# Even mixer: latent products inside the projection, and both attentions as one pipeline of 32 two-map units

### Which function is being tuned?

```python
def even_mixer(x, w_in, ...):                      # x [512, 1024], w_in [1024, 1952]
    qa, ka, va, cq, ckv, kr = jnp.split(x @ w_in, EVEN_SPLITS, axis=-1)   # 512, 512, 512, 256, 128, 32
    lam = exp(sum(lam_q1 * lam_k1)) - exp(sum(lam_q2 * lam_k2)) + lambda_init
    a_out = diff_attention(...)                    # 4 heads, 2 maps each, d = 64, values 128 wide
    b_out = latent_attention(...)                  # 8 heads
    return jnp.concatenate([a_out, b_out], axis=-1) @ w_o

# diff_attention, per head (q and k roped on 16 of 64 elements):
    p = softmax(q_m @ k_m.T * d ** -0.5)           # m = 0, 1, [512, 512] in float32
    o = (p[0] - lam * p[1]) @ v
    o = rms_norm(o, subln_g) * (1.0 - lambda_init) # over the 128 elements of a head

# latent_attention:
    q = rms_norm(c_q, q_norm_g) @ w_uq             # [512, 256] @ [256, 8 * 96]
    kv = rms_norm(c_kv, kv_norm_g) @ w_ukv         # [512, 128] @ [128, 8 * 128]
    k_rope = apply_rope(k_r, cos, sin)             # 32 wide, shared by the 8 heads
    p = softmax((q_nope @ k_nope.T + q_rope @ k_rope.T) * 96 ** -0.5)
    o = p @ v                                      # v 64 wide
```

### Which lines change?

The order of the weight chunks becomes: latent columns, the queries of the differential attention, the latent weights, its keys, its values. The products of `MlaProj` become six pieces inside the projection in high and low parts, on the unnormed latents (their gains go into the weights, their root mean squares into the eviction). `Diff` and both `Mla` become one stage, `EvenMix`, of 32 units with two maps each: 16 of one differential head, 16 of two latent heads. In the differential units, one VectorE instruction combines the unnormed maps, and the norm over a head comes once for all heads. In the latent units, scores take three fp32r products in place of one in float32, GpSimd divides the weights by their sums, and the value product holds the values stationary, so that its result comes out transposed. The transposes of q, k and the mixed rows are spread over the units. `OutRoute` waits for each mixed block in place of the end of the stage. Left out below are memory layout, constants, and the evictions of the turned blocks.

```diff
-    w = A["even_w_in_2"][0]
-    for c in range(4):
-        out["even", c] = dram_chunk(w, 8, (512 * c, min(512, 1952 - 512 * c)))
     def mla(buf):
         a = buf[:, 0:1536].rearrange("p (k n) -> p k n", k=2)
         return [(a, A["even_w_uq_2"][0].rearrange("(k p) n -> p k n", p=128)),
                 (buf[:, 1536:2560], A["even_w_ukv_2"][0])]
-    out["mla",] = mla
+    w = A["even_w_in_2"][0]
+    for c in (3, 0, "mla", 1, 2):
+        if c == "mla":
+            out["mla",] = mla
+        else:
+            out["even", c] = dram_chunk(w, 8, (512 * c, min(512, 1952 - 512 * c)))
...
-        self.plan = [(job, kk) for job in self.jobs for kk in range(8)]
+        self.plan = [(job, kk) for job in self.jobs for kk in range(job.k)]
...
+        def part(p):
+            return lambda ps: ps.rearrange("p (h d) -> p h d", h=4)[:, :, 64 * p:64 * p + 64]
+        def plain(c, n, g, dst):
+            return Job("tok", n, ("even", c), hi, lo, g, **copies(dst))
+        jobs = [plain(3, 416, 0, lambda j: M.LC[:, j, :]), plain(0, 512, 1, lambda j: M.QK[:, j, 0:512])]
+        for i in range(2):
+            jobs.append(Job("tok", 384, ("mla",), lambda kk: M.LH[:, kk, :], lambda kk: M.LL[:, kk, :], 2 + i, gain=M.qg,
+                            k=2, at=384 * i, stride=768, **scaled(
+                                0, (lambda j, i=i: M.UQ[:, 2 * i:2 * i + 2, j, :],
+                                    lambda ps: ps.rearrange("p (q n) -> p q n", q=2)))))
+        for i in range(2):
+            jobs.append(Job("tok", 512, ("mla",), lambda kk: M.LH[:, 2, :], lambda kk: M.LL[:, 2, :], 4 + i, gain=M.kg,
+                            k=1, at=1536 + 512 * i, **scaled(
+                                1, (lambda j, i=i: M.KF[:, j, 4 * i:4 * i + 4, 0:64], part(0)),
+                                (lambda j, i=i: M.VB[:, j, 256 * i:256 * i + 256].rearrange("p (h d) -> p h d", h=4),
+                                 part(1)))))
+        jobs += [plain(1, 512, 6, lambda j: M.QK[:, j, 512:1024]), plain(2, 512, 7, lambda j: M.V[:, j, :])]
+        super().__init__(K, name, prev, jobs)
...
+    def ready(self, pe, job, kk):
+        if 2 <= job.group <= 5:
+            pe.wait_ge("ev_lo", 3)
+    def pe_beside(self, pe, i):
+        K, M, S = self.K, self.M, self.S
+        if 9 <= i < 13:
+            t = i - 9
+            pe.wait_any(self.BANKS, self.name, 0, t)
+            for k in range(3):
+                r = pe.e.transpose(K.bank[t][:, 128 * k:128 * k + 128], M.LC[:, t, 128 * k:128 * k + 128], K.ident)
+            r.then_inc(*S["ev_t"](t))
+        if i in (32, 33):
+            what = "kq"[i - 32]
+            self.out(pe, 6)
+            pe.wait_ge("ev_v", what, "roped")
+            for t in range(4):
+                c = 512 if i == 32 else 0
+                r = pe.e.transpose(K.bank[i - 32][:, 128 * t:128 * t + 128], M.QK[:, t, c:c + 128], K.ident)
+            r.then_inc(*S["em_t"]("even_mix", what, 0))
...
+        if i == 23:
+            dve.wait_ge("dn_mm", self.p0 + 21)
+            for g in (2, 3):
+                self.out(dve, g)
+            for p in range(4):
+                x = M.UQ[:, p].rearrange("p t (h d) -> p t h d", h=2)[:, :, :, 64:96]
+                ropes(dve, "ev_v", x, 16, M.r2, M.scratch[:, 384 * p:384 * p + 384], "uq", p)
+        if i == 25:
+            self.out(dve, 1)
+            ropes(dve, "ev_v", M.QK[:, :, 0:512].rearrange("p t (n d) -> p t n d", n=8), 8, K.rope, M.scratch, "q")
+        if i == 30:
+            self.out(dve, 6)
+            ropes(dve, "ev_v", M.QK[:, :, 512:1024].rearrange("p t (n d) -> p t n d", n=8), 8, K.rope, M.scratch[:, 768:],
+                  "k")
+        if i == 33:
+            dve.wait_ge("ev_k", "rope")
+            dve.wait_ge("em_t", "even_mix", "k", 0)
+            v.tensor_copy(M.heads[0][1], K.bank[0][:, :]).then_inc(*S["em_lo"]("even_mix", "k", 0))
...
+        for h in (1, 2, 3):
+            for i, what in enumerate("kq"):
+                self.due[4 * h - 3 + i] = (what, h)
+        for h in range(8):
+            for i, what in enumerate(("mk", "mq")):
+                self.due[11 + 2 * h + i] = (what, h)
+        for h in range(4):
+            self.due[27 + h] = ("x", h)
+        self.claims = [self.due[n] for n in sorted(self.due)]
...
+    def pe_turn(self, pe, key):
+        K, M, S, (what, h) = self.K, self.M, self.S, key
+        i = self.claims.index(key)
+        if i:
+            self.freed(pe, self.claims[i - 1])
+        if what == "x":
+            pe.wait_ge("em_v", self.name, "mixed", h)
...
+    def pe_scores(self, pe, n):
+        K, M, S, sid, (g, t) = self.K, self.M, self.S, self.name, divmod(n, 4)
+        qs = slice(128 * t, 128 * t + 128)
+        for m in range(2):
+            if n < 16:
+                pe.wait_ge("em_hi", sid, "q", g)
+                pe.wait_ge("em_lo", sid, "k", g)
+            else:
+                for what in ("mk", "mq"):
+                    pe.wait_ge("em_lo", sid, what, 2 * (g - 4) + m)
+            s = 2 * n + m
+            if s >= 3:
+                pe.wait_ge("at_exp", sid, s - 3)
+            bank = K.bank[s % 3][:, :]
+            if n < 16:
+                q, k = M.heads[g % 2]
+                rows = slice(64 * m, 64 * m + 64)
+                r = pe.e.matmul(bank, q[rows, qs], k[rows, :], start=True, stop=True)
+            else:
+                qh, ql, kh, kl = self.pair(2 * (g - 4) + m)
+                r = mm(pe.e, bank, [(qh[:, qs], kh), (qh[:, qs], kl), (ql[:, qs], kh)])
+            r.then_inc(*S["at_qk"](sid, s))
...
+        for j in range(4):
+            ks = slice(128 * j, 128 * j + 128)
+            if n < 16:
+                r = pe.e.matmul(o[:, c], self.tbuf(n, 0)[0][:, ks], M.V[:, j, 128 * g:128 * g + 128], start=j == 0,
+                                stop=j == 3)
+            else:
+                for m in range(2):
+                    h = 2 * (g - 4) + m
+                    r = pe.e.matmul(o[64 * m:64 * m + 64, c], M.VB[:, j, 64 * h:64 * h + 64],
+                                    self.tbuf(n, m)[0][:, ks], start=j == 0, stop=j == 3, skip_group_check=True)
+        r.then_inc(*S["at_pv"](sid, n))
...
+        for n in range(self.UNITS + 4):
+            if n in self.due:
+                self.pe_turn(pe, self.due[n])
+            if n < self.UNITS:
+                self.pe_scores(pe, n)
+            if 0 <= n - 2 < self.UNITS:
+                self.pe_weights(pe, n - 2)
+            if n >= 4:
+                self.pe_values(pe, n - 4)
...
+            for m in range(2) if n < self.UNITS else ():
+                s, (e, before) = 2 * n + m, self.ebuf(n, m)
+                act.wait_ge("at_max", sid, s)
+                if before is not None and before >= 0:
+                    act.wait_ge("at_turn", sid, before, self.maps(before)[-1])
+                act.e.activation(e, K.bank[s % 3][:, :], ACT.Exp, bias=self.negm(s),
+                                 accum_out=self.sums(s)).then_inc(*S["at_exp"](sid, s))
+            u = n - 2
+            if 0 <= u < self.UNITS:
+                dst, before = self.tbuf(u, 0)
+                act.wait_ge("at_turn", sid, u, 0)
+                if before is not None and before >= 0:
+                    act.wait_ge("at_pv", sid, before)
+                act.e.activation(dst, self.turned(u)[0][0][:, :], ACT.Copy).then_inc(*S["at_ev_a"](sid, u, 0))
...
+        for n in range(self.UNITS + 5):
+            if n < self.UNITS:
+                self.dve_maximum(dve, 2 * n)
+            if 1 <= n <= self.UNITS:
+                self.dve_sums(dve, n - 1)
+            if n < self.UNITS:
+                self.dve_maximum(dve, 2 * n + 1)
+            if 1 <= n <= 16:
+                (e0, _), (e1, _) = self.ebuf(n - 1, 0), self.ebuf(n - 1, 1)
+                v.scalar_tensor_tensor(e0, e1, M.c[:, n - 1:n], e0, MUL, ADD).then_inc(*S["em_c"](sid, n - 1))
+            if n in self.due:
+                self.dve_turned(dve, self.due[n])
+            u = n - 2
+            if 16 <= u < self.UNITS:
+                dst, before = self.tbuf(u, 1)
+                dve.wait_ge("at_turn", sid, u, 1)
+                if before is not None:
+                    dve.wait_ge("at_pv", sid, before)
+                v.tensor_copy(dst, self.turned(u)[1][0][:, :]).then_inc(*S["at_ev_v"](sid, u, 1))
...
+    def pool_divide(self, pool, n):
+        pool.wait_ge("em_r", self.name, n)
+        for m in range(2):
+            e = self.ebuf(n, m)[0]
+            pool.e.tensor_scalar(e, e, self.sums(2 * n + m), None, MUL).then_inc(*self.S["em_n"](self.name, n, m))
...
+    def enter(self, pe):
+        if self.source is None:
+            pe.wait_end(self.entered)
+    def ready(self, pe, job, kk):
+        if self.source is not None:
+            pe.wait_ge("em_lo", self.source.name, "x", kk)
...
-            hi, lo = K.block(K.HTo), K.block(M.lo)
-            before.follow = add(Dense, "even_proj", [
```

(154 more changed lines are left out.)

610 lines of the change are left out of this document (213 added, 397 removed).

### What does the profiler show before the change?

How to read it: one execution, slowest core, us unless ns; L and a number is a source line. 1 busy time by engine, 2 the same in 40 slices (tenths; PEclk the granted TensorE clock), 3 DMA queues, 4 the chain that set the end, 5 groups by cost and what they waited for, 6 DMA issues and landing times.

```text
span 3684.3 us, 42208 instructions
## 1 busy us (share of the span) xinstructions
PE 3347.5 (91%) x16628; PEld 2759.5 (75%) x16629; DVE 2258.8 (61%) x3567; ACT 1816.6 (49%) x2699; POOL 337.4 (9%) x278
## 2 busy tenths in 40 slices
PE   8989999999989999998769699999969878999996
PEld 7788777877788778777437577888858767888774
DVE  5655342436655343432644688888953667989886
ACT  3333342324323332422534377888832637888784
POOL 1101000001001000000000211111100211111110
PEclk9978999999988999999789799999979998999998
DMA  4110222212110222222001489898832327999885
GB/s 151 52 55 1 69 92 90 94 69 70 48 54 1 78 83 92 92 92 83 1 23 38 194 326 361 355 353 356 352 111 92 115 106 287 360 360 364 347 356 198
DMA packets 135162, 591.16 MB, mean 160 GB/s; under 512 B 29360, under 2 KB 35632, under 8 KB 110256
## 3 DMA queue, kind: packets, MB, share of 16 engines
q1 hardware_dynamic: 115664, 570.11, 40.1%
q0 software_dynamic: 19296, 18.30, 2.1%
HBM read 594.60 MB, written 44.04 MB: 173 GB/s over the span
## 4 chain that ended last, share of the span: by engine, by line
PE 77%; DVE 10%; DMA 7%; ACT 4%; issue 2%; SPq 0%; DVEq 0%; POOL 0%; ACTq 0%; POOLq 0%
PE ps L189 63%; DMA mem<-in_w_up 5%; PE ps L1779 3%; PE ps L3229 1%; PE ps L1122 1%; PE ps L1764 1%; DMA mem<-in_w_gate 1%; PE ps L1525 1%; PE ps L1765 1%; PE ps L1766 1%; PE ps L1734 1%; PE ps L536 1%; DVE r L3349 1%; ACT r L3294 1%; DVE r L545 1%
## 5 line engine op out<-in xcount | busy, mean ns | idle before, releaser
L189 PE MATMUL ps<-r,r 128*128 128x512 f32 (+4 forms) x10880 | 2557.7, 394 | 69.7 <-DVE r L2188 23.1
L189 PEld LDWEIGHTS ps<-r,r 128*128 128x128 f32 x10880 | 2020.6, 191 | 538.3 <-issue 65.9
L3349 DVE TENSOR_TENSOR r<-mem,r 128x1024 fp32r<-128x1024 f32 x768 | 902.7, 1221 | 133.9 <-ACT r L3294 128.0
L3294 ACT ACTIVATE r<-mem 128x1024 fp32r<-128x1024 f32 x768 | 788.7, 1061 | 226.2 <-PE ps L189 142.9
L686 ACT ACTIVATE r<-mem 128x512 fp32r<-128x512 f32 (+2 forms) x512 | 334.9, 661 | 917.5 <-PE ps L189 912.1
L721 DVE TENSOR_TENSOR r<-mem,r 128x512 fp32r<-128x512 f32 (+1 forms) x272 | 185.7, 688 | 460.3 <-ACT r L686 459.1
L723 DVE SCALAR_TENSOR_TENSOR r<-mem,r 128x512 fp32r<-128x512 f32 (+2 forms) x240 | 167.8, 715 | 257.6 <-ACT r L686 255.9
L3207 POOL DMA_INDIRECT xa<-mem,memu x64 | 101.5, 1586 | 966.8 <-ACT mem L3319 966.8
L189 PE MATMUL ps<-mem 128*128 128x64 f32 (+5 forms) x752 | 131.2, 333 | 29.5 <-DMA mem<-in_nsa_cmp_w 14.9
L189 PEld LDWEIGHTS ps<-mem 128*128 128x128 f32 x752 | 111.9, 219 | 43.7 <-DMA mem<-in_nsa_cmp_w 15.3
L3147 POOL DMA_INDIRECT mem<-xd,memu x64 | 98.6, 1541 | 86.0 <-PE ps L3229 34.3
(11 more groups left out here) (365 smaller groups left out, 2947.8 us busy)
## 6 DMA issues: line engine op xcount, KB each, us to landing
mem<-in_w_up SPq DMA_DIRECT2D x80, 2048.0 KB, 18.2
mem<-in_w_down SPq DMA_DIRECT2D x80, 2048.0 KB, 8.2
mem<-in_w_gate SPq DMA_DIRECT2D x64, 2048.0 KB, 13.2
mem<-in_w_in SPq DMA_DIRECT2D x10, 2048.0 KB, 7.9
mem<-in_odd_w_qkv SPq DMA_DIRECT2D x6, 2048.0 KB, 8.0
mem<-in_w_o SPq DMA_DIRECT2D x4, 2048.0 KB, 10.5
mem<-in_rel SPq DMA_DIRECT2D x16, 512.0 KB, 3.4
mem<-in_even_w_in SPq DMA_DIRECT2D x3, 2048.0 KB, 8.0
```

Source lines behind the costliest of these rows:

```text
L189: r = e.matmul(out, a, b, start=start and i == 0, stop=stop and i == n - 1, skip_group_check=skip)
L3294: act.e.activation(wh, w, ACT.Copy).then_inc(*self.S["ex_wh"](self.l, e, i))
L3349: dve.e.tensor_tensor(wl, w, wh.bitcast(F32), SUB).then_inc(*self.S["ex_wl"](self.l, e, i))
```

### How long did it take before?

| what | us |
|---|---|
| three timed runs, median | 3677.67 |
| the profiled execution, its own time | 3685.61 |
| its span | 3684.3 |
| TensorE busy in the span | 3347.5 (91%) |
| VectorE busy | 2258.8 (61%) |
| ScalarE busy | 1816.6 (49%) |
| `even_proj`, the stretch 1653 to 1741 | 88 |
| `Diff`, 1741 to 1850: before its first scores, units, after the last unit's scores | 19, 76, 14 |
| `MlaProj`, 1850 to 1905 | 55 |
| `Mla`, first four heads, 1905 to 1949 | 44 |
| `Mla`, last four heads, 1949 to 1994 | 45 |
| `Turn` ahead of the output projection, 1994 to 2002 | 8 |

### What was expected?

The prediction took waits between engines and stage boundaries as the bound before, TensorE near full clock after. 14 + 5 + 163 = 182 us replace 262, 80 us less, giving 3598 us, range 3580 to 3625 us.

### Faster or slower?

Change in run time: -2.7%.

| what | before, us | after, us |
|---|---|---|
| timed runs, median (range) | 3677.65 (3667.71 to 3683.33) | 3579.39 (3568.60 to 3586.01) |
| ratio, 95% interval | 1 | 0.9733 (0.9701 to 0.9765) |
| the profiled execution, its own time (span) | 3685.61 (3684.3) | 3578.51 (3577.2) |
| start of the projection's products | 1653.7 | 1648.8 |
| projection's start to the first differential scores | 106.9 | 104.3 |

What follows compares the result with a forecast made beforehand.

Steps and rivals of the forecast that it cites:

- Waits, not TensorE's rate: Between projection and output projection, waits between engines and stage boundaries were said to bound the old kernel, over 262 us.
- What the change adds to the projection: In the projection: four narrow and two full added pieces, about 14 us, plus 5 us for evictions and ropes between them.
- Filling, draining and missed hand-overs between engines: In the new pipeline: 21 us on top of 142 us of TensorE work, making 163 us.
- TensorE's own work in the pipeline: In the new pipeline near full clock: differential units 54 us, latent pairs 71 us, 26 turns 17 us; 142 us together.
- the forecast for the stretch: Between the projection's end and the output projection: 182 us in place of 262, so 80 us less, all on the path.
- the scores of a differential unit: In each differential unit: two scores at 0.91 us, part of 3.4 us per unit, 54 us for 16.
- the value products of a latent pair: In each latent pair: about 1.8 us for 16 halves, part of 4.45 us per pair, 71 us for 16.
- the pair's transposes: In each latent pair: 1.3 us for transposes, part of 4.45 us per pair, 71 us for 16.
- The stages behind move with this one.: After the pipeline: the expert stage starts only once this one ends, so the whole 80 us shortens the kernel.
- The way to a slower kernel that the prediction named,: In the pipeline: engines miss each other every unit, half clock, 142 us becomes 284, about 3740 us; slower given 2%.

### Why the prediction fell short: what was right, and the step that failed

**What made the kernel 98 us faster.** Between the projection's 32 pieces and the output projection 106.7 us went, 262.1 to 155.4. Of these, 75 us are TensorE's busy time and 50 us its idle time, less the 18 us that the projection grew. The main cause is that norms, ropes, transposes and the combination of the two maps, for which TensorE had waited, now run beside its products: its idle time fell from 72 to 22 us and its mean granted clock rose from 0.82 to 0.98, so that its own work shrank too. By stretch there are three parts.

The largest, 53.7 us, is the work ahead of the two attentions: ropes, turns (transposes of queries and keys) of all heads, norms and latent products took 20.7 + 51.0 us and now take 18.0 us beside the projection's pieces. With the small work taken out from beside the products again, but the products in their new form, 19.5 us came back ahead of the first scores and 4.9 us behind them, through a clock of 0.68. With the norm chain alone left out of the old kernel, its latent stage fell from 51.0 to 29.2 us, partly since its products then took 4.57 in place of 7.34 us. Another 10 us is a wait that no run varied: the old `Diff` stage issued its eight small loads (gains, factors and the rope's table) only when the stage before had ended, and VectorE waited for the last of them. The new projection issues them at its start, 1648.8 to 1652.5 us. The rest, the products' new form and the turns now in the pipeline, was not split up by a run.

```profile
DVE mem L2306 <- DMA mem<-in_even_kv_norm_g: 10.0, 1, 10.0
```

The second part, 33.9 us, is the differential half. With the scaling on ScalarE and the addition on VectorE put back into each unit, that half rose from 59.9 to 92.0 us, and the time from 3579 to 3598 us. So the new combination is needed for the gain. It is not the whole of what the old stage lost, although the sizes are alike. In the old stage TensorE sat idle twice for 5.5 us while a norm stood between two units, and 19.9 us passed between its last scores and the next stage, mostly norms. These 31 us are gone: the norm now comes once, during the latent units, which follow without a gap. What is left of the old stage, its units without turns, is 62.8 us, little more than the 59.9 us of the new units with theirs. In the kernel before, one of the two idle times and the last one:

```profile
1810.54 2.07 PE L2329 MATMUL ps<-mem 64*128 64x512 f32 x2 [5.53 <-ACT mem L2357]
1854.34 0.88 PE L2441 MATMUL ps<-mem 128*128 128x128 f32 x3 [11.30 <-DVE mem L793]
```

The third, 19.1 us, is the latent half and the separate turn behind it. In the old kernel 23.6 of its 96.6 us were turns outside the units (6.6 and 9.1 us ahead of the first scores of its two stages, 7.9 us in the separate one); they now stand in the units. About 5 us are that two heads' value products run together: one head after the other, the latent half took 82.3 in place of 77.5 us. The rest was not split up by a run.

**Waits, not TensorE's rate, bound the old differential and latent-product stages.** The prediction said so, and the chains show it: exponentials, scaling, addition, maximum, with a granted clock of 0.79. TensorE's idle time fell from 72 to 22 us. The clock went with it: after a stall of 13 us the next products ran at half clock, the same pair of scores in 2.08 in place of 1.13 us. The Trainium skill says in "TensorE: Matmul & The Clock Gate", Part 1, that throttled is the default state and activity releases it; the trace agrees, with the same scores at 2.08 and at 1.13 us.

**What the change adds to the projection: 14 us for its six pieces and 5 us for evictions and ropes between them.** Measured 18.0 us: right as a sum. 16.4 us of it are TensorE's work, the small transposes included, and 1.5 us a wait ahead of the first scores.

**Filling, draining and missed hand-overs between engines, put at 21 us.** TensorE idled 22 us in the pipeline. The prediction gave no working for the number, so its size is luck. 16.5 of the 22 us are waits of TensorE for VectorE's part of a turn, 13.9 of them in the differential half: two of its units took 2.71 us without a turn and 4.84 us with one that waited. That chain was not in the prediction. With VectorE's part of the turn moved to the front of its step, the differential half fell to 50.1 us and the latent half rose by 6.9 us, 4.4 of them waits for GpSimd, so it was worth 2.9 us only. Emptying the pipeline at the two old boundaries cost 3.6 us each in the mean.

**The step that failed: TensorE's own work in the pipeline, put at 142 us.** It measured 114.9 us, and this is the whole 27 us by which the forecast for the stretch, 80 us less, fell short of the measured 106.7 us. Three of its prices were too high.

The first is the scores of a differential unit, counted as two products of 0.91 us. That figure was read from a latent score, which has 96 rows and no partner. The differential scores have 64 rows each, on two row halves of TensorE, and the two together take 1.06 to 1.23 us: a unit needs 2.71 in place of 3.4 us, 11 us over sixteen. In the kernel before the pair seldom ran together, since the second map's scores waited for an exponential; its timeline showed one map alone (two instructions) taking as long as both do after (four), with transposes behind them that take 0.66 us in both kernels. No run took the pair apart in the kernel after.

```profile
1782.61 1.12 PE L2329 MATMUL ps<-mem 64*128 64x512 f32 x2
1784.09 1.12 PE L2329 MATMUL ps<-mem 64*128 64x512 f32 x2 [0.36 <-ACT mem L2357]
```

The second is the value products of a latent pair, put at 1.8 us. They took 1.02 us; one head after the other, the same products took 1.51 us. So 0.5 us is the overlap of the two column halves, and 0.3 us is that sixteen products of the new form cost less than twice the old eight (0.84 us). The third is the pair's transposes, put at 1.3 us; they took 0.88 us. A latent pair needs 1.39 + 0.88 + 1.02 = 3.29 in place of 4.45 us, 19 us over sixteen. Together the units account for 30 us; some 3 us went the other way, in the first units, whose two scores took up to 2.34 us, and at a granted clock of 0.62 from 1834 to 1843 us, behind the wait for GpSimd. "TensorEngine Tiling (Array Packing)" of the Trainium skill, section Tiling Modes, says that tiles of a split array can load and multiply in parallel; the two orders of the value products agree, with 1.02 and 1.51 us.

**The stages behind move with this one.** From the output projection to the end it was 1682.3 us before and 1686.7 us after. In the five variants of the kernel after, which don't touch those stages, it was 1676.4 to 1682.2 us, so the 4.4 us are of the size by which executions differ. Right.

**The way to a slower kernel that the prediction named,** engines that miss each other in every unit and a pipeline at half clock, didn't come: the clock was 0.98 over the pipeline. With ScalarE's scaling put back it went part of that way, to 0.80 in the differential half, and even so the kernel stayed 84 us ahead of the old one.

### What carries over to other kernels?

Small chains between stages can cost more than their length: behind stalls of 4.6 to 13 us the products here ran slower (7.34 in place of 4.57 us, 2.08 in place of 1.13 us), while behind a wait of 1.5 us the first scores took 1.13 us. Put such chains, and small loads too, beside long products, and take a combination of two results out of the unit that makes them. When TensorE's work is summed, look at the rows and columns that each product uses: two products on different halves of the array count once if nothing between them waits. After such a change look for the next shared buffer or slow engine: one bank for turns (16.5 us) and GpSimd's division (2.8 us) made most of the 22 us that TensorE still idled, and taking the first away mostly moved the wait to the second.

### What did the runs show of the hardware?

- Two products of 64 rows and 512 columns in float32, on the two row halves, take 1.13 us in TensorE's timeline together, and one alone 1.12 us. Sixteen instructions in float32 with 64 stationary and 128 moving columns take 1.02 us alternating between column halves and 1.51 us when each half's eight come one after the other.
- GpSimd's multiplication of 128 x 512 by a per-row factor takes 1.56 us (1555 to 1790 ns), while squaring a tensor of that size, as a product of two operands, takes 1.04 us and two other, strided multiplications of two operands 1.22 and 1.29 us in the mean; the form with one tensor is the slower one.
- After a stall of 13 us (transposes of 1.94 us and another 0.94 us of waiting came between) the scores took 2.08 us a pair in place of 1.13 us, and the granted clock was 0.68 over the next 23 us.
